# The w_out products of the last two layers by seven products of halves, and the last norm and stores by halves

## The diff under test

The 1024 by 512 piece of w_out is cut into quarters of 512 by 256 (w11, w12, w21, w22: feature half, then column half), and the gated sum into quarters of 512 features by 128 tokens. Seven products of such quarters, some of sums of quarters (a Winograd form of Strassen's scheme), replace the eight quarter products of a plain product, for each of the two pieces. A product is four matmuls with 256 columns moving. Products 6, 4, 5 and 3 accumulate onto the bank of an earlier one, after VectorE has read it; each bank is added to its 256 columns of X when it is ready. The two pieces are interleaved in the order of OUT_ORDER. The four sums of weights of each piece are made by VectorE between the multiplications of `merge`, the four sums of tokens after it. TMB becomes two buffers. The first product of each piece waits for the first four chunks of mTB, and the others for all eight. The transposes of the next layer's first tile stand ahead of the fourteenth product. The last norm squares X in eight parts on ScalarE, scales each tile in two halves, and stores each half by itself. GpSimd's part of the norm is only the power; the scaling by 1/1024 and the epsilon move to VectorE.

```diff
+OUT_PART = {1: (0, 0), 2: (0, 0), 6: (0, 1), 4: (0, 1), 7: (1, 1), 5: (1, 1), 3: (1, 0)}
+OUT_LAST = {(0, 0): 2, (0, 1): 4, (1, 1): 5, (1, 0): 3}
+OUT_DONE = [(0, 0, 0), (0, 0, 1), (0, 1, 0), (0, 1, 1), (1, 0, 1), (1, 1, 1), (1, 0, 0), (1, 1, 0)]
+OUT_ORDER = [(0, 1), (0, 2), (0, 7), (0, 6), (1, 1), (0, 4), (1, 7), (1, 2), (1, 6), (1, 4), (0, 5), (1, 5), (0, 3), (1, 3)]
...
-        TMB, mTB = mo.take(256), r3(mo.take(2048), 8)
-        fr, zzB, f2 = mo.take(1024), mo.take(1024), mo.take(4)
+        TMB, mTB = [mo.take(256) for _ in range(2)], r3(mo.take(2048), 8)
+        fr, zzB, f2 = mo.take(1024), mo.take(2048), mo.take(16)
+
+
+        WO = [{s: r3(x.rearrange("p a b -> p (a b)")[:, 0:1024] if s == "2" else x.rearrange("p a b -> p (a b)")[:, 1024:2048], 4)
+               for s in "23"} for x in (AT, NL)]
+        for j in range(2):
+            WO[j]["4"] = r3(XM.rearrange("p a b -> p (a b)")[:, 1024 * j:1024 * j + 1024], 4)
+        TO = {s: r3(Yf[:, 512 * i:512 * i + 512], 4) for i, s in enumerate("1234")}
...
-            seq = [(("mb", l, i), mb_dve.at(l, i)) for i in range(8, 16)] + [(("ob", l, 2 + i), ob_x.at(l, i)) for i in range(4)]
+            seq = [(("mb", l, i), mb_dve.at(l, i)) for i in range(8, 16)]
+            seq += [(("ou", 2 + l, j, x), out_added(l, j, {1: 3, 2: 2, 7: 4}[x])) for j, x in OUT_ORDER if x in (1, 2, 7)]
...
-                s.wait_ge(fn_x.at(1, t))
-                fetch(out[128 * t:128 * t + 128, :], X[:, 1024 * t:1024 * t + 1024], d_out)
+                for hf in range(2):
+                    x = slice(512 * hf, 512 * hf + 512)
+                    s.wait_ge(fn_x.at(1, 2 * t + hf))
+                    fetch(out[128 * t:128 * t + 128, x], X[:, 1024 * t:1024 * t + 1024][:, x], d_out)
...
-                p.wait_ge(mb_dve.end(l), mb_add.end(l))
-                for i, (t, hf) in enumerate((t, hf) for t in range(2) for hf in range(2)):
-                    w = use(f"b{l}o{hf}", 8)
-                    if l == 0 and i == 3:
+                for i, (j, x) in enumerate(OUT_ORDER):
+                    if l == 0 and i == 13:
                         input_b(1, 0)
-                    token(bank("ob", l, 2 + i), w, 512, mTB, 128 * t).then_inc(ob_pe.hit(l, i), 1)
+                    out_product(l, j, x).then_inc(ob_pe.hit(l, i), 1)
+
+            def out_product(l, j, x):
+
+                w = use(f"b{l}o{j}", 8)
+                _, s, t, _ = WINOGRAD[[y[0] for y in WINOGRAD].index(x)]
+                if x in (1, 2, 7):
+                    b = bank("ou", 2 + l, j, x)
+                else:
+                    b = psum("ou", 2 + l, j, 7 if x == 4 else 1)
+                    p.wait_ge(out_added(l, j, {6: 1, 5: 6, 4: 7, 3: 5}[x]))
+                p.wait_ge(mb_dve.at(l, 11), mb_add.at(l, 3) if x == 1 else mb_add.end(l))
+                if len(s) == 1:
+                    p.wait_ge(out_weights(l, j, s))
+                if len(t) == 1:
+                    p.wait_ge(out_tokens(l, t))
+                W = quarter(w, 1, 2) if s == "1" else WO[j][s] if len(s) == 1 else quarter(w, s[1], s[0])
+                H = TO[t] if len(t) == 1 else mTB[:, 4 * int(t[0]) - 4:4 * int(t[0]), 128 * int(t[1]) - 128:128 * int(t[1])]
+                for k in range(4):
+                    ins = mm(b[:, 0:256], H[:, k, :], W[:, k, :], x in (1, 2, 7) and k == 0, k == 3)
+                return ins
...
-                    a.wait_ge(ob_x.at(0, 2 * t + 1) if l else ln_x.at(1, t))
+                    a.wait_ge(ob_x.at(0, 13 if t else 9) if l else ln_x.at(1, t))
...
-                for t in range(2 if l else 0):
-                    a.wait_ge(ob_x.at(1, 2 * t + 1), fn_ms.at(1, 0) if t else None)
-                    e.activation(zzB, X[:, 1024 * t:1024 * t + 1024], ACT.Square, accum_out=f2[:, 0:1]
-                                 ).then_inc(fn_sq.hit(1, t), 1)
+                for i, (t, j, f) in enumerate(OUT_DONE if l else ()):
+                    o = 1024 * t + 512 * j + 256 * f
+                    a.wait_ge(out_added(1, j, OUT_LAST[(t, f)]))
+                    e.activation(zzB[:, 256 * i:256 * i + 256], X[:, o:o + 256], ACT.Square, accum_out=f2[:, i:i + 1]).then_inc(fn_sq.hit(1, i), 1)
...
-                        v.wait_ge(mb_pe.at(l, i), db_copied(l, f"m{bi}{j}", c), mb_add.at(l, i - 9) if i > 8 else None)
-                        stt(TMB if bi else mTB[:, 4 * j + c, :], SIGB[(j, bi, c)], 1.0, psum("mb", l, i)[:, 0:256],
+                        v.wait_ge(mb_pe.at(l, i), db_copied(l, f"m{bi}{j}", c), mb_add.at(l, i - 10) if i > 9 else None)
+                        stt(TMB[i % 2] if bi else mTB[:, 4 * j + c, :], SIGB[(j, bi, c)], 1.0, psum("mb", l, i)[:, 0:256],
...
+                sums = out_weight_sums(l)
+                for n, _ in enumerate(merge(l, 1)):
+                    if n % 2:
+                        next(sums)
+                out_sums = out_token_sums(l)
+                next(out_sums)
+                next(out_sums)
+                for i, (j, x) in enumerate(OUT_ORDER):
+                    t, f = OUT_PART[x]
+                    o = X[:, 1024 * t + 512 * j + 256 * f:1024 * t + 512 * j + 256 * f + 256]
+                    v.wait_ge(ob_pe.at(l, i), out_added(l, j, {2: 1, 4: 6, 5: 7}[x]) if x in (2, 4, 5) else None)
+                    stt(o, psum("ou", 2 + l, j, {2: 2, 7: 7, 4: 7}.get(x, 1))[:, 0:256], 0.5, o, ALU.mult, ALU.add
+                        ).then_inc(ob_x.hit(l, i), 1)
+                    next(out_sums, None)
+                    if l and i in (10, 13):
+                        last_norm(i == 13)
...
+            def out_weight_sums(l):
+
+                for j in range(2):
+                    w11, w12, w21, w22 = (quarter(weights(f"b{l}o{j}", 8), k, f) for f, k in ("11", "12", "21", "22"))
+                    v.wait_ge(pieces[f"b{l}o{j}"][2])
+                    tt(WO[j]["3"], w11, w21, ALU.subtract).then_inc(ob_w.hit(l, 4 * j), 1)
+                    yield
+                    v.wait_ge(out_weights(l, j, "3"))
+                    tt(WO[j]["2"], w22, WO[j]["3"], ALU.subtract).then_inc(ob_w.hit(l, 4 * j + 1), 1)
+                    yield
+                    tt(w21, w21, w22, ALU.add).then_inc(ob_w.hit(l, 4 * j + 2), 1)
+                    yield
+                    v.wait_ge(out_weights(l, j, "2"))
+                    tt(WO[j]["4"], w12, WO[j]["2"], ALU.subtract).then_inc(ob_w.hit(l, 4 * j + 3), 1)
+                    yield
+
+            def out_token_sums(l):
+
+                h11, h21, h12, h22 = (mTB[:, 4 * k:4 * k + 4, 128 * t:128 * t + 128] for t in range(2) for k in range(2))
+                v.wait_ge(mb_add.at(l, 3))
+                tt(TO["1"], h12, h11, ALU.subtract).then_inc(ob_t.hit(l, 0), 1)
+                yield
+                v.wait_ge(mb_add.end(l))
+                tt(TO["3"], h22, h12, ALU.subtract).then_inc(ob_t.hit(l, 1), 1)
+                yield
+                v.wait_ge(out_tokens(l, "1"))
+                tt(TO["2"], h22, TO["1"], ALU.subtract).then_inc(ob_t.hit(l, 2), 1)
+                yield
+                v.wait_ge(out_tokens(l, "2"))
+                tt(TO["4"], h21, TO["2"], ALU.subtract).then_inc(ob_t.hit(l, 3), 1)
+
+            def last_norm(t):
+
+                ms = f2[:, 8 + t:9 + t]
+                v.wait_ge(fn_sq.at(1, 4 * t + 3))
+                e.tensor_reduce(ms, f2[:, 4 * t:4 * t + 4], AX, ALU.add).then_inc(v.own(), 1)
+                v.wait_ge(v.now())
+                ts(ms, ms, 1.0 / 1024, EPS, ALU.mult, ALU.add).then_inc(fn_ms.hit(1, t), 1)
+                v.wait_ge(fn_rs.at(1, t), landed(d_fr))
+                for hf in range(2):
                     x = X[:, 1024 * t + 512 * hf:1024 * t + 512 * hf + 512]
-                    v.wait_ge(ob_pe.at(l, i))
-                    stt(x, psum("ob", l, 2 + i), 0.5, x, ALU.mult, ALU.add).then_inc(ob_x.hit(l, i), 1)
-                    if l and hf:
-                        x = X[:, 1024 * t:1024 * t + 1024]
-                        v.wait_ge(fn_sq.at(1, t))
-                        ts(f2[:, 1:2], f2[:, 0:1], 1.0 / 1024, None, ALU.mult).then_inc(fn_ms.hit(1, t), 1)
-                        v.wait_ge(fn_rs.at(1, t), landed(d_fr), ob_x.at(1, i))
-                        stt(x, x, f2[:, 2:3], fr, ALU.mult, ALU.mult).then_inc(fn_x.hit(1, t), 1)
+                    stt(x, x, ms, fr[:, 512 * hf:512 * hf + 512], ALU.mult, ALU.mult).then_inc(fn_x.hit(1, 2 * t + hf), 1)
...
-                    tt(m, m, TMB, ALU.add).then_inc(mb_add.hit(l, i - 8), 1)
+                    tt(m, m, TMB[i % 2], ALU.add).then_inc(mb_add.hit(l, i - 8), 1)
...
-                    rstd(f2[:, 2:3], f2[:, 1:2]).then_inc(fn_rs.hit(1, t), 1)
+                    tt(ms, ms, mhalf, ALU.pow).then_inc(fn_rs.hit(1, t), 1)
```

(30 more changed lines are left out.)

## The computation

```python
def hybrid_mixer(h, w_in, ...):
    ...
    gate = jax.nn.sigmoid(gate_lg + gate_b).reshape(bsz, seq, N_BRANCH, D_MODEL)
    y = gate[:, :, 0] * y_a + gate[:, :, 1] * y_b
    return y @ w_out                      # (256, 1024) @ (1024, 1024)

def second_block(x, ...):
    for l in range(DEPTH):                # DEPTH = 2
        h = rms_norm_2(x, norm_w[l])
        x = x + hybrid_mixer(h, ...)
    return rms_norm_2(x, final_norm_w)    # x * rsqrt(mean(x * x) + 1e-6) * w
```

## The kernel as it stood

| | before |
|---|---|
| median of 3 runs (lowest to highest) | 1541.52 us (1540.02 to 1543.2) |
| span of the profiled execution | 1542.9 us |
| TensorE busy | 1491.6 us (97%) |
| VectorE busy | 754.8 us (49%) |
| ScalarE busy | 430.0 us (28%) |
| GpSimd busy | 287.9 us (19%) |
| chain that ended last, TensorE's share | 90% |
| HBM traffic over the span | 119 GB/s |

### Profiler output for the unedited kernel

One profiled execution on the slowest core, in us unless ns is written; L12 is line 12 of the kernel. 1 busy time (PEld: TensorE's weight loads), 2 busy tenths in 40 slices (PEclk: granted clock), 3 DMA queues, 4 the chain that ended last, 5 costly groups with the idle time before them and its releaser, 6 DMA issues.

```text
span 1542.9 us, 20421 instructions
## 1 busy us (share of the span) xinstructions
PE 1491.6 (97%) x8416; PEld 1125.4 (73%) x8416; DVE 754.8 (49%) x1546; ACT 430.0 (28%) x846; POOL 287.9 (19%) x314
## 2 busy tenths in 40 slices
PE   6989999999999999999999999999999999999997
PEld 2578776455788884655968988588888758888873
DVE  1266655552634333532646721375687217568721
ACT  1132354423121220131335430134223213422320
POOL 0234102210566431130112211110100101010010
PEclk9999999999999999999999999999999999999999
DMA  8632224300122213331322253422412342231231
GB/s 367 232 156 110 110 110 164 137 28 17 66 99 108 95 55 113 139 110 55 116 104 110 110 219 127 191 110 110 152 69 110 120 166 110 110 146 75 99 119 41
DMA packets 17376, 184.31 MB, mean 119 GB/s; under 512 B 2306, under 2 KB 2818, under 8 KB 4740
## 3 DMA queue, kind: packets, MB, share of 16 engines
q1 hardware_dynamic: 17284, 183.01, 31.2%
HBM read 181.95 MB, written 1.05 MB: 119 GB/s over the span
## 4 chain that ended last, share of the span: by engine, by line
PE 90%; ACT 3%; issue 2%; DVE 2%; DMA 1%; POOL 1%; SPq 0%; POOLq 0%; ACTq 0%; DVEq 0%
PE ps L850 87%; PE ps L905 3%; DMA arena<-in_wf 1%; POOL arena L2607 1%; ACT arena L1459 1%; DVE arena L1933 1%; ACT L1887 0%; ACT L1885 0%; DVE arena L1927 0%; DVE arena L1930 0%; ACT arena L1755 0%; ACT arena L1885 0%; ACT arena L1771 0%; ACT L1773 0%; ACT L1771 0%
## 5 line engine op out<-in xcount | busy, mean ns | idle before, releaser
L850 PE MATMUL ps<-arena 128*128 128x256 f32 (+9 forms) x7924 | 1441.7, 366 | 36.1 <-DMA arena<-in_wf 13.2
L850 PEld LDWEIGHTS ps<-arena 128*128 128x128 f32 (+6 forms) x7924 | 1072.7, 178 | 374.3 <-issue 235.7
L2607 POOL TENSOR_TENSOR arena<-arena 128x256 f32<-128x256 f32 (+6 forms) x254 | 254.3, 1022 | 822.2 <-DVE arena L1933 392.9
L1933 DVE SCALAR_TENSOR_TENSOR arena<-arena 128x256 f32<-128x256 f32 (+4 forms) x482 | 237.7, 546 | 114.7 <-ACT arena L1653 18.2
L1459 ACT ACTIVATE arena<-ps 128x512 f32<-128x512 f32 (+3 forms) x312 | 149.8, 499 | 481.7 <-PE ps L850 392.7
L1927 DVE TENSOR_TENSOR arena<-arena 128x1024 f32<-128x1024 f32 (+12 forms) x253 | 204.9, 836 | 160.0 <-ACT arena L1459 91.0
L1933 DVE SCALAR_TENSOR_TENSOR arena<-arena,ps 128x256 f32<-128x256 f32 (+2 forms) x109 | 47.5, 445 | 151.9 <-PE ps L850 92.2
L1927 DVE TENSOR_TENSOR arena<-ps,arena 128x512 f32<-128x512 f32 (+16 forms) x141 | 60.0, 450 | 124.1 <-PE ps L850 115.4
L905 PEld LDWEIGHTS ps<-arena 128*128 128x128 f32 x488 | 55.6, 141 | 33.0 <-issue 20.5
L905 PE MATMUL ps<-arena 128*128 128x128 f32 x488 | 72.0, 277 | 6.3 <-DVE arena L1927 2.0
L1930 DVE TENSOR_SCALAR arena<-arena 128x256 f32<-128x256 f32 (+9 forms) x181 | 62.1, 378 | 15.7 <-POOL arena L2607 10.8
(11 more groups left out here) (96 smaller groups left out, 295.6 us busy)
## 6 DMA issues: line engine op xcount, KB each, us to landing
arena<-in_wf SPq DMA_DIRECT2D x69, 2048.0 KB, 8.0
arena<-in_wf SPq DMA_DIRECT2D x22, 1024.0 KB, 7.1
arena<-in_wf SPq DMA_DIRECT2D x2, 1152.0 KB, 7.8
arena<-in_xinT SPq DMA_DIRECT2D x2, 1024.0 KB, 16.0
arena<-in_xin SPq DMA_DIRECT2D x4, 512.0 KB, 3.7
arena<-in_rp SPq DMA_DIRECT2D x2, 1024.0 KB, 8.1
arena<-in_consts SPq DMA_DIRECT2D x1, 1410.0 KB, 19.5
arena<-in_pa SPq DMA_DIRECT2D x2, 532.0 KB, 9.8
```

The lines of the kernel that those rows point to most:

```text
L850: return e.matmul(o, l, r, start=start, stop=stop, skip_group_check=True)
L1933: return e.scalar_tensor_tensor(out=o, in0=x, scalar=s, in1=y, op0=op0, op1=op1)
L2607: return e.tensor_tensor(o, x, y, op)
```

## On the chip

About level: a run takes 0.25% less time than it did.

The kernel after the change takes 1538.2 us (1535.78 to 1539.87, 8 runs), beside 1542.86 us for the kernel before on the same chip (8 runs). The ratio is 0.9975, with a 95% interval of 0.9964 to 0.9986: 3.9 us faster (2.2 to 5.6), where 10.5 us was forecast.

What follows compares the result with a forecast made beforehand. TensorE was taken to bound the kernel where the change acts, through w_out's 64 matmul records; 9.6 (both layers) - 0.3 (transposes) + 1.2 (tail) = 10.5 us faster, so 1531.0 us, range 1528.5 to 1534.5.

Steps and rivals of the forecast that it cites:

- So 4.8 us come off each layer, 9.6 in all: At w_out in each layer: shorter products save 3.5 us and a filled TensorE idle gap 1.3 us.
- The products: At w_out: fourteen new products at 1.73 us each take 24.2 us against 27.72, 3.5 less per layer.
- the closed gap at their start: Between last merge product and w_out: TensorE's 1.3 us idle is filled, as the first new product needs only finished chunks.
- VectorE's weight sums just fit the pitch: In the merge: a weight sum of 1.23 us behind each multiplication of 0.42 makes 1.65 in a pitch of 1.73.
- the way to the other side: Merge: VectorE's sums and GpSimd's additions slow each other, stalling products about 4 us per layer, 1539 us; given little (same 0.06).
- the milder case: In the merge: with banks eight deep, a backlog of 0.2 us per sum costs about 1 us a layer (1533).
- The transposes: Earlier layer's end: transposes one product (1.73 us) from the end, evictions 2.17 us on ScalarE; TensorE loses about 0.3 us.
- The tail: Last norm and stores: smaller last square, addition and store, scaling split in two; an estimated 1.2 us less.

## Review

### Why the prediction was wrong

The prediction said that the kernel would be 10.5 us faster; it is 3.9 us faster (ratio 0.9975, 0.9964 to 0.9986). The direction was right. The step that failed is the one that said "So 4.8 us come off each layer, 9.6 in all". In the last layer 4.1 us did. In the earlier layer none reached the end: it became 1.9 us longer. The sum had no term for the weights of the next layer, whose load waits for memory that the products release.

**The main cause: in the earlier layer TensorE runs into the next layer's first weights.** The piece b1q0, the first large one of those weights, takes over part of the memory of b0o0, the first half of w_out's columns, and the program issues its load only when b0o0 has been given back.

- In the kernel before that was after the third of four products. The load was issued at 1256.63, 34.3 us after the first gated multiplication of the merge. In the changed kernel the order interleaves the two halves, and b0o0 is given back after the thirteenth of fourteen products. The load was issued at 1255.69, 35.3 us after the same instant: 1.0 us later, although the products as a whole ended sooner.
- TensorE came to that piece 4.1 us sooner. In the changed kernel it got there at 1259.96 (1256.32 + 3.64), 39.6 us after the same instant. Before, the fourth product ended at 1264.31 and 16 records of b1ab took 1.74 us (b1ab is the small piece ahead of b1q0; in the kernel before the 80 records of both, to the transposes, take 8.70), which is 1266.05, or 43.75 us.
- So the two came 5.1 us closer together. About 1.0 us of that had been slack, by an estimate that gives the load of the kernel before the changed one's 8.39 us. The rest is the wait: 4.16 us, from 1259.96 to 1264.12.
- Behind the wait the granted clock was 0.60 over 3.9 us. The 64 records that follow took 8.88 us until the transposes, where at a clock of 1.00 they take 6.96 (64/80 of 8.70): 1.9 us more.

The balance is -4.1 + 4.2 + 1.9, or about 2 us more, and the stretch from the first gated multiplication of the merge to the next layer's second transposes did grow from 50.72 to 52.65 us. With b1q0 moved to memory that is free at the end of the merge, and nothing else altered but the place of the small piece b1ab, the wait was gone, the clock stayed at 1.00, the stretch took 46.60 us, and the kernel took 0.9954 (0.9938 to 0.9970) of the time before; that is 7.1 us, and the 2.8 us between it and the 9.9 us of the stretches stay open. The same move in the kernel before was worth nothing (1.0008, 0.9998 to 1.0017). The seven products in the earlier layer alone made the kernel slower, 1.0018 (1.0004 to 1.0032), and leaving them out there cost no gain that the runs can show (0.9973, 0.9961 to 0.9984). A second execution of the changed program had the same wait, 4.3 us.

Part of that wait the products themselves did not need. The thirteenth product multiplies a sum of weights kept in another buffer; the last one to read b0o0's memory is the eleventh, two products or 3.5 us earlier. By an estimate from these rows, giving b0o0 back there would issue the load 3.5 us sooner and leave some 0.7 us of the wait of 4.16. No run tried it.

On the clock, the Trainium skill, "TensorE: Matmul & The Clock Gate", section "HAM oscillation — how this bites in real kernels", describes a matmul kernel whose wait on a DMA for the next slice of an operand drops the array to the lower clock, so that the work behind the wait starts slow. The traces here agree: in all three executions with a wait of 3.6 to 4.3 us on this load the granted clock behind it was 0.50 to 0.62 over some 4 us.

**The products.** The prediction gave 1.73 us to each of fourteen and 1.3 us for the closed gap at their start, 4.8 us a layer. In the last layer TensorE needed 24.95 us from its last merge product to its last matmul (1503.35 to 1528.30), against 29.05 us (1506.35 to 1535.40): 4.1 us. With the load out of the way the earlier layer gave 4.1 us too. Of the missing 0.7 us, 0.50 is the wait for GpSimd's last addition. The rest lies, by an estimate, in the sum: the 27.72 us of the four old products hold 0.26 us beyond four pitches of 6.865 us (VectorE adds their banks at 1514.84, 1521.70 and 1528.57), and the 24.2 us of fourteen pitches left such a tail out.

**VectorE and GpSimd.** The prediction said that VectorE's weight sums just fit the pitch, and they did: 1.22 us each, pitch 1.73, 0.17 us free. It named as the way to the other side that these sums and GpSimd's additions slow each other, with up to 4 us a layer. Only GpSimd was slowed. Its additions took 0.72 us alone and 1.64 each beside the sums, just inside the pitch of 1.73, so that none fell behind. What it cost was the one wait of 0.50 us per layer, less than the 1 us given for the milder case. It isn't the cause of the miss, and that the 1539 us given for this way lie near the measured 1538.2 is chance. The Trainium skill, "GPSIMD Engine Reference", section "1. Specifications", lists contention for the shared SBUF interfaces with VectorE instructions that have two SBUF inputs, and the weight sums are of that kind; the rows agree.

**The transposes.** The prediction took off 0.3 us because the transposes of the next layer's first tile come later, one product from the end. They cost nothing: the records behind them follow without a gap.

**The tail.** For the shorter norm and the smaller stores the prediction gave 1.2 us; it was 1.6. From the last matmul to the last VectorE operation took 3.45 us against 4.44, and from there to the end of the span, where the last store lies, 2.45 us against 3.06.

The last layer and the tail together gained 5.7 us where the prediction had 6.0. So nearly the whole miss is the earlier layer: 4.5 us forecast, 1.9 us lost, which is 6.4 us of the 6.6 between 10.5 and 3.9.

### What to carry to other kernels

When work on the busiest engine is shortened, follow that engine past the end of the shortened stretch to the next thing it must wait for, and compare the two dates: when it now arrives, and when that load is now issued. A new order of products also moves the release of every buffer that they read; a piece that was free after three quarters of the stage and is now free after thirteen fourteenths can cost more than the products save. Look up which product really reads the buffer last, and tie its release to that one. Where two profiled spans differ by more than the timed runs do, cut them at instants that both share, and count only the stretches that the change touches.

### What the runs showed of the hardware that was not expected

- A wait of 3.6 to 4.3 us on TensorE cost 1.9 to 2.9 us more behind it, in three executions of three: the same 64 records took 8.88, 8.88 and 9.90 us to the transposes, against 6.96 at the full clock.
- GpSimd's addition of 128x256 float32 took 0.72 us alone and 1.64 us while VectorE added or subtracted 128x1024 float32 from SBUF; VectorE's took 1.22 us beside it and 1.23 us with GpSimd idle. So GpSimd alone was slowed.
- Untouched stretches varied by up to 3.8 us between single executions (start to A, 1220.21 to 1224.01 us), as much as the whole measured effect. One such step is the clock: behind a row of short waits on ScalarE ahead of C it was low in the kernel before, but not in the changed one (rows of the windows, TensorE alone, of the kernel before and of the changed one):

```profile
1471.10:1475.00 3.90, 3.86 (x10) 0.56 0.00 0
```

```profile
1469.80:1473.70 3.90, 3.87 (x18) 1.00 0.02 4
```

The second execution of the changed program had it low there too (0.56 over 3.9 us), so it is not the change's doing.
